# Moving the lower-matrix score products of six head pairs to the end of the preceding projection unit

### What does this kernel compute?

```
h = rms_norm(x, attn_norm_g)
proj = h @ w_in                                  # 35 units of 128 columns here
shifted = proj + (prev_token(proj) - proj) * mu  # r, k, v of 8 pairs of heads, and the low ranks
w_log = -softplus(-(w0 + tanh(h_w) @ w2)) - 0.5  # "lora": decay
decay = exp(-exp(w_log))
a = sigmoid(a0 + h_a @ a2)                       # "lora": gate
kk = normalised(k * k_k);  k = k * (1 + (a - 1) * k_a)
state_t = state_{t-1} * decay_t + (state_{t-1} @ -kk_t) (kk_t * a_t)^T + v_t k_t^T
```

### What does the change do?

`lower_pe(n - 2)`, for the six pairs 0 to 5, is called at the end of unit 3n + 2, directly behind `lora_of(n)`, and no longer at the end of unit 3n + 3. In unit numbers: 8, 11, 14, 17, 20 and 23 in place of 9, 12, 15, 18, 21 and 24. The calls for pairs 6 and 7, and everything on the other engines, stay.

```diff
                     if j >= 2 and part == 0:
                         if n < RW_B:
                             lora_of(n)
-                    if part == 1 and 0 <= n - 2 < RW_B - 2:
-                        lower_pe(n - 2)
+                        if 0 <= n - 2 < RW_B - 2:
+                            lower_pe(n - 2)
                     if j == 26:
                         lower_pe(RW_B - 2)
```

### What did one profiled run look like?

One profiled execution on the slowest core, in us unless ns is written; L12 is line 12 of the kernel. 1 busy time (PEld: TensorE's weight loads), 2 busy tenths in 40 slices (PEclk: granted clock), 3 DMA queues, 4 the chain that ended last, 5 costly groups with the idle time before them and its releaser, 6 DMA issues.

```text
span 2197.9 us, 38279 instructions
## 1 busy us (share of the span) xinstructions
PE 2164.1 (98%) x14331; PEld 1889.3 (86%) x14331; DVE 1704.1 (78%) x2861; ACT 1080.7 (49%) x1445; POOL 546.1 (25%) x225
## 2 busy tenths in 40 slices
PE   7999999999999999999999999999999999999997
PEld 6888888888888888899999887888888888888886
DVE  7799788886899688888888565888888875447887
ACT  6555464445555654556555644444444443333454
POOL 4776731018776620210002312200000000000001
PEclk9999999999999999999999999999999999999999
DMA  7555445555555455554455301555555555555554
GB/s 257 187 175 180 161 174 190 188 179 208 175 180 187 154 179 186 191 188 172 154 171 181 96 22 45 189 188 191 190 181 185 188 191 191 182 184 189 191 211 171
DMA packets 69030, 384.73 MB, mean 175 GB/s; under 512 B 15088, under 2 KB 22768, under 8 KB 23984
## 3 DMA queue, kind: packets, MB, share of 16 engines
q1 hardware_dynamic: 68912, 383.09, 49.2%
HBM read 379.89 MB, written 3.18 MB: 174 GB/s over the span
## 4 chain that ended last, share of the span: by engine, by line
PE 70%; POOL 15%; issue 10%; DVE 2%; ACT 1%; DMA 1%; SPq 0%; POOLq 0%; DVEq 0%; ACTq 0%
PE ps L259 33%; PE ps L260 18%; POOL low L241 14%; PE ps L247 4%; PE ps L248 3%; PE ps L249 3%; PE ps L262 2%; DMA raw<-weights_dram 1%; PE ps L1878 1%; PE ps L1937 0%; PE ps L1929 0%; PE ps L1867 0%; PE ps L2102 0%; PE ps L1946 0%; DVE low L234 0%
## 5 line engine op out<-in xcount | busy, mean ns | idle before, releaser
L259 PE MATMUL ps<-opA,whi 128*128 128x512 f32 x2460 | 871.2, 394 | 0.0
L260 PE MATMUL ps<-opA,low 128*128 128x256 f32 x2624 | 706.6, 279 | 0.2 <-DVE opA L985 0.2
L229 ACT ACTIVATE whi<-raw 128x2048 fp32r<-128x2048 f32 x346 | 660.8, 1910 | 82.3 <-DMA raw<-weights_dram 80.2
L234 DVE TENSOR_TENSOR low<-raw,whi 128x2048 fp32r<-128x2048 f32 x252 | 583.4, 2316 | 70.9 <-ACT whi L229 55.0
L259 PEld LDWEIGHTS ps<-opA,whi 128*128 128x128 f32 x2460 | 461.0, 187 | 105.8 <-issue 3.0
L241 POOL TENSOR_TENSOR low<-raw,whi 128x2048 fp32r<-128x2048 f32 x95 | 436.5, 4612 | 452.5 <-ACT whi L229 426.0
L259 PE MATMUL ps<-opB,whi 128*128 128x512 f32 x1380 | 495.9, 399 | 14.2 <-DVE opB L418 11.7
L260 PEld LDWEIGHTS ps<-opA,low 128*128 128x128 f32 x2624 | 491.9, 187 | 14.6 <-DVE opA L985 0.5
L260 PE MATMUL ps<-opB,low 128*128 128x256 f32 x1472 | 398.2, 281 | 0.0
L259 PEld LDWEIGHTS ps<-opB,whi 128*128 128x128 f32 x1380 | 260.3, 189 | 78.9 <-DVE low L412 10.5
L268 ACT ACTIVATE crossed<-ps 128x256 f32<-128x256 f32 x167 | 64.3, 385 | 485.6 <-PE ps L262 485.5
(11 more groups left out here) (409 smaller groups left out, 2610.1 us busy)
## 6 DMA issues: line engine op xcount, KB each, us to landing
raw<-weights_dram SPq DMA_DIRECT2D x350, 1024.0 KB, 4.8
bias_t<-table_dram SPq DMA_DIRECT2D x16, 384.0 KB, 6.0
hT<-xT_dram SPq DMA_DIRECT2D x4, 512.0 KB, 9.0
out_dram<-hT SPq DMA_DIRECT2D x3, 512.0 KB, 2.8
lora_g<-lora_dram SPq DMA_DIRECT2D x1, 1024.0 KB, 5.0
p_in<-pT_dram SPq DMA_DIRECT2D x2, 256.0 KB, 5.1
lora_wa<-lora_dram SPq DMA_DIRECT2D x1, 512.0 KB, 6.7
chunk_mats_dram<-compact SPq DMA_DIRECT2D x4, 128.0 KB, 3.3
```

Of the source, the lines that this page charges most:

```text
L229: act.activation(whi[:, v % RING, :], raw[:, v % RING, :], ACT.Copy).then_inc(hi_done.sem, 1)
L234: v_.tensor_tensor(wlo(v % RING, 0, width), raw[:, v % RING, 0:width], whi[:, v % RING, 0:width].bitcast(F32), ALU.subtract).then_inc(lo_d ...
L259: pe.matmul(*cross, start=start, stop=False)
L260: mm = pe.matmul(ps[:, b, 0:T], wlo(s, w0, w0 + P), op[:, k, 0:T], start=False, stop=False)
```

### How fast was the old version?

| what | before |
|---|---|
| median of the runs | 2200.12 us |
| profiled execution: span | 2197.9 us |
| PE busy | 2164.1 us (98%) |
| PEld busy | 1889.3 us (86%) |
| DVE busy | 1704.1 us (78%) |
| ACT busy | 1080.7 us (49%) |
| POOL busy | 546.1 us (25%) |
| DMA, mean | 175 GB/s |
| chain that ended last | PE 70%, POOL 15%, issue 10%, DVE 2% |
| granted TensorE clock | 9 (90% or more) in all 40 slices |

### What happened to the run time?

Run time went up by 0.74%.

The changed kernel takes 2215.35 us (median of 4 runs, 2214.74 to 2217.35) against 2199.6 us before (4 runs). That is 15.75 us more; the ratio is 1.0074 with a 95% interval of 1.0062 to 1.0086. The forecast was 2210.4 us in a range of 2206.8 to 2213.2: the right direction, but the time lies above the range. The profiled execution has a span of 2213.0 us, 15.1 us more than the 2197.9 us of the profile before.

What follows compares the result with a forecast made beforehand. TensorE was taken to bound the stage: 10.8 us of waits, less about 0.1 us at each of six seams, much of it eaten by restarts, net about +10.3 us. Predicted 2210.4 us, range 2206.8 to 2213.2.

Steps and rivals of the forecast that it cites:

- TensorE bounds the stage, so a wait put into its queue lengthens it: From 1010 to 1130 us TensorE is busy 120.00 of 120.00 us; any added wait lengthens the stage unless something later was waiting.
- The scaled operands are ready in time; the banks are not: Unit 14: scaling ends at 1049.14 us, before the shift at 1052.59; the copies emptying the banks end 2.90 us after shift start.
- 2.4 us of waiting at units 11 and 14, 2.0 us at 17, 20 and 23, 10.8 us in all: TensorE stands still until VectorE's copies behind the shift end: 2 x 2.4 + 3 x 2.0 = 10.8 us; pair 0 has no wait.
- About 0.1 us saved at each of six joints between small products and unit: On TensorE one seam between small products and unit falls away in six places, saving about 0.1 us of start each.
- Restarting behind each wait eats much of that; net about +10.3 us: TensorE's restart behind each wait eats much of the seam saving, leaving a net of about +10.3 us.
- The rival, a later wait that absorbs the stalls: A later TensorE wait on VectorE or ScalarE, behind the projection, absorbs most of 10 us; near 2201 us; within 0.2%: 0.06.

### Why was the prediction right in direction and too low in size?

The main cause of the measured loss is a wait of TensorE. The change makes it ask, at the end of units 11, 14, 17, 20 and 23, for PSUM banks that VectorE empties (the copies of the previous pair's lower matrix) only behind the token shift of that same unit, and the shift starts when the unit ends. TensorE stands idle there for 11.1 us in all, 10.5 us net, and the idle stretches bring its clock down for another 4.5 us. With the wait alone put into the kernel before, and no product moved, the kernel took 2216.22 us, as much as the changed one (2215.35 us). With the copies put ahead of the shift and the products in their new place it took 2200.66 us, no measurable difference from before.

Below, a turn is the stretch of the stage that belongs to one head pair, from one pair's head sums on TensorE to the next pair's. Point by point:

- *TensorE bounds the stage, so a wait put into its queue lengthens it.* Right. From 1010 to 1130 us it was busy for 120.00 of 120.00 us before and for 108.92 us after, and the turns with a wait went from 19.79 us to between 21.73 and 23.63 us.
- *The scaled operands are ready in time; the banks are not.* Right: all the idle time in front of the moved products is put down to the copies, none to the scaling.
- *2.4 us of waiting at units 11 and 14, 2.0 us at 17, 20 and 23, 10.8 us in all.* Right to 0.3 us: 2.46 us at unit 14, 2.06 us at unit 23, 11.1 us in all. Both terms came from subtracting starts in the timeline of the kernel before.
- *About 0.1 us saved at each of six joints between small products and unit.* About right where there is a wait, and there net of the restart: a wait of 2.46 us made its turn 2.34 us longer, one of 2.06 us 1.94 us. Too small for pair 0, which has the joint and no wait: its turn takes 19.40 us in place of 19.80.
- *Restarting behind each wait eats much of that; net about +10.3 us.* This is the step that failed. Its only price for an idle stretch is a short delay of the restart; it has no term for the clock, and says nothing of why the clock should stay up. (Its sum does not follow its own words either: 10.8 less 0.6 us leaves 0.1 us for the restarts, not "much" of 0.6.) In the profiled run the clock fell to 1.2 GHz for 3.4 us behind three of the five waits. Each time that cost 1.5 us, by two turns of equal work and equal wait that took 23.63 us with the lower clock and 22.13 us without: 4.5 us, the largest part of what the forecast lacks. With each wait filled by nine matmuls whose results nobody reads, the clock stayed up in the stage and the time was 2210.68 us, close to the 2210.4 us that the forecast gave for waiting alone. That it comes so close is in part luck: the forecast lacked the next point and started from a kernel before of 2200.12 us, and the one measured beside this run took 2199.0 us.
- *A term that the forecast doesn't have: pair 6.* Between units 24 and 25 the products of pair 5 are gone, so TensorE comes earlier to pair 6's products. VectorE cannot come earlier to the copies that these products wait for: in the kernel before it works without idle time from unit 24's shift (1118.55 us) to their end (1131.62 us). There is a new wait of 0.9 us, and the turn is 0.8 us longer. The whole stage: 10.5 - 0.4 + 0.8 + 4.5 = 15.4 us, against a forecast of 10.3. The time lies 4.95 us and not 5.4 us above the forecast, as that started from 2200.12 us and the kernel before took 2199.6 us.
- *The rival, a later wait that absorbs the stalls.* It did not come true: the stage is 15.4 us longer and the span 15.1 us. Outside the stage the profiles differ by where a single fall of the clock lies: the changed kernel has one from 17.6 us on and reaches the stage 1.2 us late, the kernel before has one from 1361.6 us on and loses about 1 us there.

The trace of the kernel before already showed what an idle stretch can do to the clock: the only one of more than 1.5 us behind its first 30 us, 1.86 us up to 1360.05 us, is followed by 3.4 us at 1.2 GHz. The profile's clock row, in 40 slices of 55 us, reads 9 there; only a stretch of a few us shows it.

The Trainium skill, page "TensorE: Matmul & The Clock Gate", section Terms, says that of every N clock pulses K are let through, and puts the penalty at about the time at the lower clock times (1 - K/N), which is one half at 1.2 of 2.4 GHz. An estimate from it is 3.4 x 0.5 = 1.7 us for each stretch. The trace agrees roughly, with 1.5 us: the starts move from 0.12 to 0.21 us apart, which is a little less than twice.

What stays open: why three of five equal waits were followed by the lower clock in one kernel and four of five in the other. In the changed kernel waits of 2.45 and 2.46 us differ in it, and so do three of 2.06 us, so the length of the wait alone does not decide it in these traces.

### What carries over to other kernels?

Before a product is moved ahead in a full TensorE queue, look for every semaphore that it waits on, also for the one that frees its PSUM bank, and find that releaser in the other engine's program: here it stood behind an instruction that itself waited for the end of the same unit, and the timeline of before gave the wait to a few per cent. Add to the wait what the clock may do behind it: 4.5 us on 10.5 us here. Look in the trace of before for an idle stretch of similar length and read the granted clock in the few us behind it. Moving the releaser ahead into idle time of its own engine takes most of the wait away, but here that only brought the kernel back to about where it was: a rest of 0.2 us of each wait and the new wait at pair 6 used up what the joints saved.

### What did the runs show of the hardware?

Idle stretches of TensorE of about 2.0 to 2.5 us, between stretches in which it was wholly busy, were enough to bring the clock from 2.4 to 1.2 GHz: behind three of five in the changed kernel, behind four of five in the kernel before with only the wait put in, behind none of five when matmuls with unread results filled them. One more idle stretch, of 1.85 or 1.86 us in a later stage, is common to the five traces (the kernel before, the changed one and the three experiments); the clock fell behind it in three of them. Between 30 and 2190 us the five traces together have 15 idle stretches of 1.85 to 2.46 us, and no longer one. With ten of them came a fall of the clock, which began between 0.4 us ahead of their end and 1.6 us behind it; there is no fall anywhere else in that time.

The lower clock lasted 3.4 us each time, even with the engine busy throughout, and could begin well after work had resumed: in the changed kernel the products started at 1036.61 us and the matmuls slowed from 1038.19 us. In an engine's busy share such a stretch is invisible; the granted clock by stretch, or the number of matmuls in it, shows it.
